# The low part of the second half of every weight chunk: from VectorE to GpSimd

**Profile.** How to read it: one execution, slowest core, us unless ns; L and a number is a source line. 1 busy time by engine, 2 the same in 40 slices (tenths; PEclk the granted TensorE clock), 3 DMA queues, 4 the chain that set the end, 5 groups by cost and what they waited for, 6 DMA issues and landing times. The chain is left out here.

```text
span 3433.9 us, 41122 instructions
## 1 busy us (share of the span) xinstructions
PE 3251.9 (95%) x17456; PEld 2656.3 (77%) x17456; DVE 1532.0 (45%) x2127; ACT 1139.9 (33%) x1704; POOL 1.2 (0%) x6
## 2 busy tenths in 40 slices
PE   8888999999999899999998987999999999989998
PEld 6766888888776788888887865788888877578876
DVE  5744546554443564555423355522223545442233
ACT  4314443222325444322234235421113433342222
POOL 0000000000000000000000000000000000000000
PEclk9999999999999999999999999999999999999999
DMA  4112326773231132677321400322222342033322
GB/s 146 62 56 74 113 73 163 185 188 116 74 114 62 35 101 74 165 186 185 115 86 68 93 13 17 114 65 64 62 62 98 123 126 75 7 106 96 98 100 78
DMA packets 418150, 329.55 MB, mean 96 GB/s; under 512 B 23464, under 2 KB 358888, under 8 KB 417712
## 3 DMA queue, kind: packets, MB, share of 16 engines
q1 hardware_dynamic: 401872, 317.66, 31.3%
q10 hardware_dynamic: 16096, 9.26, 1.1%
HBM read 324.74 MB, written 2.15 MB: 95 GB/s over the span
## 5 line engine op out<-in xcount | busy, mean ns | idle before, releaser
L314 DVE TENSOR_TENSOR w_lo<-raw,w_hi 128x1024 fp32r<-128x1024 f32 (+1 forms) x494 | 570.1, 1196 | 796.2 <-ACT w_hi L302 795.6
L302 ACT CAST w_hi<-raw 128x1024 fp32r<-128x1024 f32 (+1 forms) x494 | 483.0, 1027 | 1035.4 <-PE ps L357 779.0
L355 PE MATMUL ps<-slots,w_hi 128*128 128x512 f32 (+1 forms) x1680 | 662.3, 394 | 43.0 <-DVE w_lo L314 16.1
L357 PE MATMUL ps<-slots,w_lo 128*128 128x512 f32 (+1 forms) x1680 | 643.7, 383 | 0.0
L356 PE MATMUL ps<-slots,w_hi 128*128 128x512 f32 (+1 forms) x1680 | 643.4, 383 | 0.0
L355 PE MATMUL ps<-hT_hi,w_hi 128*128 128x512 f32 (+2 forms) x1360 | 485.6, 357 | 12.6 <-DVE w_lo L314 4.0
L356 PE MATMUL ps<-hT_lo,w_hi 128*128 128x512 f32 (+2 forms) x1360 | 479.9, 353 | 0.0
L357 PE MATMUL ps<-hT_hi,w_lo 128*128 128x512 f32 (+2 forms) x1360 | 479.4, 352 | 0.0
L355 PEld LDWEIGHTS ps<-slots,w_hi 128*128 128x128 f32 x1680 | 317.9, 189 | 118.2 <-issue 36.2
L356 PEld LDWEIGHTS ps<-slots,w_hi 128*128 128x128 f32 x1680 | 317.9, 189 | 64.6 <-issue 6.3
L357 PEld LDWEIGHTS ps<-slots,w_lo 128*128 128x128 f32 x1680 | 317.6, 189 | 62.5
(11 more groups left out here) (395 smaller groups left out, 3501.1 us busy)
## 6 DMA issues: line engine op xcount, KB each, us to landing
scratch_sb<-in_ada_w SPq DMA_DIRECT2D x96, 512.0 KB, 6.4
raw<-in_ffn_w_in SPq DMA_DIRECT2D x88, 512.0 KB, 7.3
raw<-in_ffn_w_down SPq DMA_DIRECT2D x30, 1024.0 KB, 5.0
raw<-in_ffn_w_gate SPq DMA_DIRECT2D x44, 512.0 KB, 4.1
raw<-in_ffn_w_up SPq DMA_DIRECT2D x44, 512.0 KB, 5.3
raw<-in_ffn_w_out SPq DMA_DIRECT2D x20, 1024.0 KB, 5.0
raw<-in_ev_w_in SPq DMA_DIRECT2D x16, 1024.0 KB, 5.3
raw<-in_xa_w_kv SPq DMA_DIRECT2D x16, 1024.0 KB, 5.2
```

Of the source, the lines that this page charges most:

```text
L302: act.copy(self.split_chunk(c)[0][:, half], self.raw_chunk(c)[:, half]).then_inc(self.split_hi, 1)
L314: ins = dve.tensor_tensor(lo[:, half], self.raw_chunk(c)[:, half], hi[:, half].bitcast(F32), ALU.subtract)
L355: pe.matmul(out, w[0], x[0], start=first, stop=False)
L357: return pe.matmul(out, w[1], x[0], start=False, stop=last)
```

**Timings so far.**

| | before |
|---|---|
| time, median of 3 runs | 3434.07 us (3432.58 to 3437.15) |
| profiled execution: its time | 3435.72 us |
| profiled execution: its span | 3433.9 us |
| TensorE matmuls busy | 3251.9 us, 95% |
| TensorE weight loads busy | 2656.3 us, 77% |
| VectorE busy | 1532.0 us, 45% |
| ScalarE busy | 1139.9 us, 33% |
| GpSimd busy | 1.2 us, 6 instructions |
| granted TensorE clock, mean | 0.981 of full speed |

**Task.**

```python
def swiglu(h, w_gate, w_up, w_down):
    return (jax.nn.silu(h @ w_gate) * (h @ w_up)) @ w_down

def _conv_ffn(h, w_in, conv_w, conv_b, w_out):
    gate, up = _split_cols(h @ w_in, (D_FF, D_FF))
    gate = _causal_dwconv(gate, conv_w, conv_b)
    return (jax.nn.gelu(gate) * up) @ w_out
...
    # first block, for each of two layers: a mixer, attention over a memory of 256 tokens, a feed-forward part
    x = x + _memory_cross_attention(...)
    x = x + _conv_ffn(_rms(x, ffn_norm_g[l]), ffn_w_in[l], ffn_conv_w[l], ffn_conv_b[l], ffn_w_out[l])
...
    # second block, for each of two layers: a mixer, then swiglu; the first layer also for 256 context tokens
    x = x + g_m * y
    x = x + g_f * swiglu(modulate(rmsnorm(x, norm_ffn_w[i]), sh_f, sc_f), ffn_w_gate[i], ffn_w_up[i], ffn_w_down[i])
```

**Modification.** The low part of the second half of a chunk is formed by GpSimd instead of VectorE, with a semaphore of its own; TensorE and the reload of a slot wait for both. GpSimd takes these subtractions in the order of the chunks. The two fills with zeros that GpSimd did in the stage `hgrn_core` are done by VectorE.

```diff
+        self.split_lo_pool = ctx.enter_context(nc.semaphore("weights_split_lo_pool"))
...
             elif before is not None:
                 sp.wait_ge(self.split_lo, self.nth[before] + 1)
+                sp.wait_ge(self.split_lo_pool, self.nth[before] + 1)
...
             for x, half in enumerate(self.halves(c)):
-                dve.wait_ge(self.split_hi, 2 * self.nth[c] + 1 + x)
-                ins = dve.tensor_tensor(lo[:, half], self.raw_chunk(c)[:, half], hi[:, half].bitcast(F32), ALU.subtract)
-            ins.then_inc(self.split_lo, 1)
+                eng, done = ((dve, self.split_lo), (self.nc.gpsimd, self.split_lo_pool))[x]
+                eng.wait_ge(self.split_hi, 2 * self.nth[c] + 1 + x)
+                eng.tensor_tensor(lo[:, half], self.raw_chunk(c)[:, half], hi[:, half].bitcast(F32), ALU.subtract).then_inc(done, 1)
...
         pe.wait_ge(self.split_lo, self.nth[c] + 1)
+        pe.wait_ge(self.split_lo_pool, self.nth[c] + 1)
...
-        "pe:core_mixed", "pool:hg_cleared")
+        "pe:core_mixed", "dve:hg_cleared")
...
-    @block.gpsimd
-    def _(pool):
-        k.join(pool, "pe", "dve", "act", "pool")
-        pool.memset(sc[0], 0.0)
-        pool.memset(sc[1], 0.0).then_inc(*s_cleared.up(1))
+    @block.vector
+    def _(dve):
+        k.join(dve, "pe", "dve", "act", "pool")
+        dve.memset(sc[0], 0.0)
+        dve.memset(sc[1], 0.0).then_inc(*s_cleared.up(1))
```

**Predicted.** TensorE was taken to bound the kernel. About 10 us for 12 bare splits and a few for newly bare chunks, against about 5 us of VectorE relief, gave about +9 us: 3443 us, 8 times in 10 between 3429 and 3466 us.

**Effect.** The kernel now needs 0.67% more time.

The kernel is slower: 3455.87 us (median of 4 runs, 3454.31 to 3457.98) against 3434.79 us before. The ratio is 1.0067, with a 95% interval of 1.0051 to 1.0083.

A forecast was written before the change was run, and what follows sets the result against it.

The forecast's parts named there:

- That most splits hide behind matmuls: Weight split beside TensorE's matmuls: taking half of 494 subtractions, about 285 us, off VectorE buys nothing where matmuls are in hand.
- The delay of a bare split: Split with no matmuls to hide it: GpSimd's second subtraction delays it by -0.3 to +1.9 us, about +0.8 us in the middle.
- The number of bare splits: Where TensorE idles for the split: about 8 to 12, perhaps some shorter chunks; about 10 us over 12, plus a few.
- More if the engines disturb each other's reads: In a bare split, the delay is larger if GpSimd and VectorE disturb each other's reads; no size given.
- The relief of VectorE: VectorE's late work behind two subtractions, such as before the hT_lo wait, moves up about 1.2 us; worth about 5 us together.
- The strongest way to the other side: In most bare splits VectorE's queue, not the cast, held back the second subtraction; near 3426 us; faster overall had chance 0.16.

**Why the prediction was right, and what it mis-sized.**

The kernel got slower by 0.67%, 3455.87 against 3434.79 us. The main cause is that TensorE waits longer: in the two profiled executions it is not busy for 197.0 us against 182.0 us, which is 15.0 of the 22.3 us by which the span grew. These waits have two sources.

- GpSimd takes 2.48 us in the median for the low part of a half that takes VectorE 1.22 us. The split of a chunk, from its first cast half to its last low half, lasts 3.51 instead of 2.39 us, and TensorE waits for it in 17 of 247 chunks, 13.8 us more than before. In 12 of the 17 GpSimd ran undisturbed; in the other five it met VectorE's first half and took 3.1 to 3.5 us. With GpSimd in these 17 alone, TensorE was not busy for 191.7 us.
- While GpSimd subtracts, a VectorE instruction with both operands in SBUF stands still, and four waits of TensorE for VectorE grew by 4.9 us. With GpSimd in the other 230 chunks alone, TensorE was not busy for 187.9 us.

With VectorE on both halves behind the second semaphore it was 182.1 us. The two sources are narrowed down further by two runs. GpSimd in 29 chunks alone, those 17 and twelve in which a VectorE result was awaited, took 3452.56 us against 3432.69 (ratio 1.0053, 1.0040 to 1.0065). GpSimd in the other 218 alone gave 1.0017 (1.0007 to 1.0027), with TensorE not busy for 181.6 us; two semaphores with no subtraction on GpSimd gave 1.0012 (1.0002 to 1.0022). The remaining 7.3 us of the span are longer busy time of TensorE, most of it in matmuls at the lower level of its clock; what lowered the clock is open.

The prediction's steps, one by one:

- **That most splits hide behind matmuls, so that the 285 us taken off VectorE buy nothing: right.** TensorE waited for the split in 17 of 247 chunks. VectorE's share of busy time fell from 45% to 40%, and the time rose.
- **The delay of a bare split (one with no matmuls to hide it), "-0.3 to +1.9 us, about +0.8 us in the middle": right in kind, 0.3 us too low.** GpSimd takes 2.48 us in the median for 1024 columns, where the prediction's middle was some 2.1 us. The split grew by 1.12 us in the median; the prediction's formula, the distance of the two cast halves plus GpSimd's time less VectorE's two subtractions (1.03 + 2.48 - 2.37 us), gives 1.14 us. By the Trainium skill (GPSIMD Engine Reference, Elementwise — side-by-side cycle accounting) an add of two float32 inputs of 2048 elements takes GpSimd 1.96 times as long as VectorE. This trace agrees, with 2.48 to 1.23 us in the medians for a subtraction of 1024 elements, 2.0 times.
- **The number of bare splits, 8 to 12 "and some shorter chunks": too low.** It was 17, and TensorE's wait for them went from 29.1 to 45.9 us. Some 3.0 us of that had been a wait for other work, which leaves 13.8 us: 9.0 us in the eight old places and 4.8 us in the nine new ones. The prediction's price was 10 us and "a few", so this term came out in size, in part by luck: more places than counted, at less than a whole delay each, and 1.5 us because the first cast of the profiled run began late. With GpSimd in these 17 chunks alone the ratio was 1.0035 (1.0024 to 1.0046), about half of the loss.
- **"More if the engines disturb each other's reads": this was named and given no price, and it is the step that was missing from the sum.** It cost 4.9 us at four waits of TensorE for VectorE. VectorE's instructions with both operands in SBUF stood still while GpSimd's subtraction ran: a scan took 3.42 instead of 1.22 us, a sum 2.19 instead of 0.69 us. Twelve chunks more on GpSimd, chosen for such held instructions, raised the ratio from 1.0035 to 1.0053, with intervals that overlap a little (1.0024 to 1.0046, 1.0040 to 1.0065); the four waits of TensorE for VectorE grew by 1.0 to 1.4 us each with them, and went back without them. The Trainium skill says the same (SBUF — State Buffer, Who interferes with whom): a VectorE instruction with two SBUF inputs contends with a GpSimd instruction that reads SBUF; one with at most one SBUF input does not, unless it runs in one of the modes that use two ports; the shared ports are an exclusive lock, and the order of issue decides who blocks. The traces agree as far as they go: of 74 instructions with an input in PSUM that began beside GpSimd none took more than 0.02 us longer, and a sum with such an input kept its 0.68 us. In which mode an instruction ran no run here shows.
- **The relief of VectorE, "worth about 5 us together": about right in size.** Matched matmul by matmul, waits of TensorE that shrank gave back 6.6 us in 12 places, the 3.8 us wait for hT_lo among them, which took 2.9 us; not all of this need be the relief. Taking the new waits for the split (13.8 us), those four waits (4.9 us) and TensorE's longer busy time (7.3 us) from the 22.3 us of the two spans leaves -3.7 us for all else, the relief and some smaller grown waits included.
- **The strongest way to the other side, that VectorE's queue and not the cast held back the second subtraction in most bare splits: did not hold.** In six of the eight splits that TensorE awaited before, VectorE's first subtraction began 0.03 us after the first cast half. In the other two it began 1.02 us after it, but there GpSimd's subtraction, beginning together with VectorE's, took 3.42 us. Even with the halves swapped, GpSimd first, the split took 3.56 us and the kernel 3471.95 us against 3433.2: VectorE's half waited for GpSimd's end and took 2.41 us in the mean.
- **Not in the sum at all: 7.3 us of TensorE's busy time.** The granted clock was lower: 0.978 to 0.979 in the four runs after the change, 0.980 to 0.984 in 22 runs of the kernel before, taken later. Of these 22, the two at 0.984 took 3425.5 and 3425.9 us and the five at 0.980 took 3435.0 to 3437.4 us. By these rows the mean difference of 0.003 is worth some 8 us, an estimate. In a second set of 15 runs of the kernel before, on another chip, the two at 0.979 took 3437.5 and 3438.9 us; the two after the change at 0.979 took 3454.3 and 3455.3 us, so that some 16 us remain at an equal clock, about the 15.0 us of waits. What lowered the clock was not tested. It need not be GpSimd's work: with two semaphores and no subtraction on GpSimd the clock was 0.979 to 0.982.

The range of 3429 to 3466 us held the time; the likeliest time, 3443 us, was 13 us low. The longer split was priced about right; the held VectorE instructions (4.9 us) and TensorE's longer busy time (7.3 us) had no price, and it was the width of the range that took them in.

**What to carry to other kernels.**

Before an elementwise operation with two SBUF operands goes to GpSimd, look at what VectorE does at the same time: if it too reads two operands from SBUF, here the two ran one after the other, the half given away took twice its time, and it held up what VectorE had next. Count the places where the engine that needs the result has nothing else to do: here 29 of 247 subtractions decided, and VectorE's share of busy time said nothing. A part moved to an idle engine helps only if the chain ends earlier, so add up the chain with the two parts in a row.

**What the runs showed of the hardware.**

The holding goes both ways. GpSimd, beginning at 112.70 us in the middle of a row of VectorE operations on SBUF operands, took 5.12 us instead of 2.48 (timeline after). The row ran on at its usual pace until 115.60 us, without letting GpSimd in between two instructions, and GpSimd ended 2.22 us later:

```profile
112.70 5.12 POOL L317 TENSOR_TENSOR w_lo<-raw,w_hi 128x1024 fp32r<-128x1024 f32 x1 [10.16 <-ACT w_hi L304]
```

It was not only two-input operations that were held: 15 instructions that multiply one SBUF tensor by a column of scalars and add another column (0.55 us by themselves) took 16.0 us longer in all.

TensorE's granted clock is at the lower of its two levels, 1.2 GHz, for 26 short stretches of 3.4 to 13.7 us within the span after the change, 151.7 us in all, against 23 stretches and 133.7 us before; the mean clock is 0.978 against 0.981. One of the new ones, beside an earlier stretch of the same work, in the profile's stretches (bounds, length, busy time of PE, PEld, DVE, ACT, POOL, then TensorE's clock, DMA share and GB/s):

```profile
1163.00:1166.40 3.40, 2.00 (x13) 1.60 (x14) 2.06 (x8) 2.12 (x7) 0.00 (x0) 1.00 0.00 0
1174.50:1177.90 3.40, 2.98 (x14) 2.99 (x15) 1.46 (x3) 2.10 (x4) 2.19 (x1) 0.51 0.02 7
```

Ahead of it and at its start TensorE ran short groups of matmuls with waits of 0.97, 1.23 and 0.89 us for VectorE between them; 14 matmuls then took 2.98 us where 13 had taken 2.00. The same three waits stood at the same matmuls before the change, as long to 0.01 us, and there the clock stayed at its upper level. So the waits just ahead of this stretch had not grown. With the halves swapped there was more waiting (212.6 us not busy) and only 133.9 us at the lower level. Matched one by one, matmuls that ran at the lower level in either trace account for 4.8 of TensorE's 7.3 us. What brings such a stretch about stays open.
